# Expert unit early in ring place 4, memory and late keys inside the expert steps, half a down unit in the attention buffer

## The chip, the cores and the metric

One core of a Trainium2 chip runs the whole program. The metric is device microseconds of one execution, the median of the runs shown. TensorE (PE) multiplies, VectorE (DVE) and ScalarE (ACT) work elementwise, SP issues most DMAs, all through sixteen DMA engines. The granted clock is the share of TensorE's full rate (2.4 GHz; half is 1.2 GHz) that the chip allowed in a stretch.

## The reference

Two transformer blocks over 256 tokens of width 1024, all float32, one after the other. The first has a gated convolution branch and a differential attention branch, merged through `w_conv_out`, `w_attn_out` and `w_out`, and then a mixture of 32 experts. The second has four mixers, a cross attention to 256 memory tokens, and a convolutional feed-forward layer.

```python
merged = (gates[:, :, 0] * jnp.matmul(conv_out, w_conv_out[l])
          + gates[:, :, 1] * jnp.matmul(attn_out, w_attn_out[l]))
x = x + jnp.matmul(merged, w_out[l])
h2 = rms_norm(x, ffn_norm_g[l])
x = x + hierarchical_moe(h2, w_router_group[l], ..., w_gate_e[l], w_up_e[l], w_down_e[l])
...
# an expert, for the tokens routed to it
hid = jax.nn.silu(jnp.matmul(xb, w_g[e])) * jnp.matmul(xb, w_u[e])
return jnp.matmul(hid, w_d[e]) * wb[:, None]
...
# second block, cross attention
k, v = jnp.split(memn @ w_kv, 2, axis=-1)     # memn = rms_norm_2(mem, g_mem)
```

Each token picks one of four groups and two experts in it.

## The kernel before

The first block's dense part runs with weights that SP loads into a ring of six places of 2 MiB (`ring[0]` to `ring[5]`); where precision wants it, a weight or an activation is split by ScalarE into a rounded high part and by VectorE into the rest (`round_attn_out` and `rest_of_attn_out` for `w_attn_out`, `round_out` and `rest_of_out` for `w_out`). The high part of `w_attn_out` stands in place 4.

The experts run in eight steps of four (`expert_step`, two steps a turn). A step needs twelve units of 2 MiB: gate units 0 to 3, up units 4 to 7, down units 8 to 11, a down unit being half the rows of two experts. The weights of all 32 experts go through once. Eight places hold them, in the order 0 to 5, HS (the buffer of the normalized activations) and QVP (that of query, values and padding). TensorE tells `used[s]` when a place is read, SP waits for it and loads the next unit; `expert_unit` says which unit stands where. In step 0 unit 5 stands in two halves elsewhere (`spare`: the buffer `mrg` and a part of the constants), so place 4 and the others move up. SP carries out its list strictly in order, and a wait in it holds everything behind; the list of the first two steps is written out by hand in `first_turn`. In step 0 the first halves of units 9, 10 and 11 are loaded as soon as TensorE has read the first half of units 0, 1 and 2 (`half_used`), their second halves when the places are free.

Within a step TensorE multiplies the gathered rows by the gate units (part 0), by the up units (part 1), gathers the rows of the next step, turns the hidden activations, multiplies by the down units and adds the result up with a combine product.

The memory's keys and values for the second block are worked in. ScalarE issues the DMA of the 256 memory tokens into half of the attention buffer `att`, squares and scales them; TensorE turns them between attention outputs 4 and 5 (`turned_memory`, recorded at L727), ScalarE copies them into `qko`. Key columns 512 to 767 (`keys_w`) are loaded early into the constants' part, columns 768 to 1023 (`late_w`) into `big`. TensorE takes key heads 4 and 5 in chunks between the routing matmuls (`keys_by_chunks`, L921), and 6 and 7 ahead of part 1 of step 0 (`late_keys`, L1046). The values follow steps 0 and 1 (`memory_values`, L1169), the first four keys the second (`memory_keys`, L1183).

The signal `used[s]` is put onto a later matmul through the list `freed`: `tell(mm)` gives the next entry to that matmul. So a place is told free only when TensorE comes to the next matmul that tells.

The routing runs from L955 (logits) over VectorE (`member`), `scores` (positions, L734) and `gather` (L1031). The steps that follow are the twelve-unit loop at L554 and L557 on SP and L1111 and L1141 on TensorE.

## Time and profile before

| | us |
|---|---|
| runs | 1021.7, 1022.42, 1023.98 |
| median | 1022.42 |
| span of the profiled execution | 1020.2 |
| TensorE busy | 896.4 |
| VectorE busy | 455.0 |
| ScalarE busy | 377.9 |

The span runs from the first to the last instruction of the profiled execution; the time of a run holds also what lies before and behind it. The profile moved 305.48 MB by DMA. In the rows below, times count from the span's start; in a timeline row xN is the number of instructions that were merged, and in brackets stands the idle time before them with what ended it. The DMA share can be a little over 1, as packets are counted by their own durations.

### The profile page before, as it was taken

Reading aid. Unit: us, or ns where it says so; the run is one execution under the profiler, and the core shown is the slowest. Engines: PE = TensorE matmul, PEld = TensorE weight load, DVE = VectorE, ACT = ScalarE, POOL = GpSimd, SP = SyncE. Lnnn points to the kernel's source line nnn. Section 1 sums busy time; section 2 is a strip of 40 time slices with the busy share of each in tenths; the row PEclk is TensorE's granted clock in tenths of the full one; section 3 lists DMA queues with packets and bytes.
Section 4 is the critical chain, followed back from the end, with each engine's and each line's share of the span. In section 5 each row is a group of like instructions: output and inputs, shape, how many; then the busy total and the mean of one; then the engine's idle time right before and its main releaser. Section 6 shows DMA issues by size and latency. Waiting matters only on the chain.

```text
span 1020.2 us, 14548 instructions
## 1 busy us (share of the span) xinstructions
PE 896.4 (88%) x6120; PEld 660.8 (65%) x6120; DVE 455.0 (45%) x816; ACT 377.9 (37%) x592; POOL 13.2 (1%) x18
## 2 busy tenths in 40 slices
PE   7999999999888767668577766999999999999997
PEld 7989989854346322214122221488999999999886
DVE  6899767501010010101001010188666579888842
ACT  5569684310010100001000000348655766566632
POOL 1002000000000000000000000000100000000000
PEclk9999999999899978879887797999999999999999
DMA  9857867999999999999999999972524255654541
GB/s 332 283 211 141 289 230 298 393 407 428 416 409 428 421 427 422 428 424 429 427 419 429 422 429 424 402 282 83 183 97 155 88 164 195 202 179 166 188 184 42
DMA packets 80606, 305.48 MB, mean 299 GB/s; under 512 B 4259, under 2 KB 31012, under 8 KB 64930
## 3 DMA queue, kind: packets, MB, share of 16 engines
q1 hardware_dynamic: 76640, 298.82, 74.3%
q0 software_dynamic: 2448, 4.72, 2.6%
q10 hardware_dynamic: 1458, 1.07, 0.3%
q8 instruction: 45, 0.74, 0.3%
q14 instruction: 15, 0.12, 0.0%
HBM read 303.03 MB, written 1.05 MB: 298 GB/s over the span
## 4 chain that ended last, share of the span: by engine, by line
PE 64%; DMA 28%; DVE 4%; ACT 2%; SPq 1%; issue 1%; PEldq 0%; ACTq 0%; DVEq 0%
PE bank L1455 11%; DMA ring<-in_w_down_e_dram 9%; DMA ring<-in_w_gate_e_dram 9%; DMA ring<-in_w_up_e_dram 8%; PE bank L1111 7%; PE bank L1473 6%; PE bank L836 4%; PE bank L1335 3%; PE bank L1350 3%; PE bank L800 3%; PE bank L734 3%; PE bank L1169 3%; DMA qvpr<-in_w_down_e_dram 2%; PE bank L1141 2%; PE bank L707 2%; PE bank L987 2%
## 5 line engine op out<-in xcount | busy, mean ns | idle before, releaser
L1111 PE MATMUL bank<-ring,big 128*32 128x512 f32 x768 | 164.6, 709 | 79.1 <-DMA ring<-in_w_up_e_dram 41.7
L1111 PEld LDWEIGHTS bank<-ring,big 128*32 128x32 f32 x768 | 38.7, 127 | 197.2 <-issue 90.7
L356 DVE TENSOR_TENSOR ring_parts<-ring,ring_parts 128x2048 fp32r<-128x2048 f32 (+1 forms) x54 | 118.9, 2247 | 30.1 <-ACT ring_parts L348 29.7
L348 ACT ACTIVATE ring_parts<-ring 128x2048 fp32r<-128x2048 f32 (+1 forms) x53 | 96.7, 1874 | 47.5 <-DMA ring<-in_w_down_dram 21.5
L1455 PE MATMUL bank<-mrg_parts,ring_parts 128*128 128x256 f32 x640 | 82.3, 281 | 0.0
L2381 DVE TENSOR_TENSOR xT<-bank,xT 128x512 f32<-128x512 f32 x32 | 22.1, 691 | 131.0 <-PE bank L1155 131.0
L1455 PEld LDWEIGHTS bank<-mrg_parts,ring_parts 128*128 128x128 f32 x640 | 78.5, 189 | 0.0
L2338 DVE TENSOR_TENSOR big<-big,const 128x128 f32<-128x128 f32 x14 | 3.5, 289 | 153.5 <-PE bank L1098 153.5
L1111 PE MATMUL bank<-hs,big 128*32 128x512 f32 x128 | 69.9, 701 | 0.0
L1111 PE MATMUL bank<-qvpr,big 128*32 128x512 f32 x112 | 62.9, 716 | 1.1 <-DMA qvpr<-in_w_gate_e_dram 1.1
L1703 ACT ACTIVATE big<-bank 128x512 f32<-128x512 f32 x16 | 9.6, 597 | 138.3 <-PE bank L1031 138.3
L1141 PE MATMUL bank<-ring,big 128*32 128x512 f32 x336 | 44.6, 657 | 16.1 <-DMA ring<-in_w_down_e_dram 13.3
L2377 DVE TENSOR_TENSOR big<-bank,big 128x512 f32<-128x512 f32 x8 | 5.5, 691 | 117.2 <-PE bank L1111 117.2
L1473 PE MATMUL bank<-ring_parts,big_parts 128*128 128x512 f32 x176 | 54.5, 390 | 0.0
L1716 ACT ACTIVATE big<-bank 128x512 f32<-128x512 f32 x8 | 4.8, 597 | 129.8 <-PE bank L1111 129.8
L2069 DVE SCALAR_TENSOR_TENSOR big<-qvpr,par,big 128x256 f32<-128x256 f32 x120 | 48.0, 478 | 0.0
L1455 PE MATMUL bank<-qvpr_parts,ring_parts 128*128 128x256 f32 x320 | 44.9, 282 | 0.4 <-DVE qvpr_parts L2595 0.4
L1455 PEld LDWEIGHTS bank<-qvpr_parts,ring_parts 128*128 128x128 f32 x320 | 41.0, 190 | 0.6 <-DVE qvpr_parts L2595 0.6
L1141 PEld LDWEIGHTS bank<-ring,big 128*32 128x32 f32 x336 | 12.4, 119 | 42.6 <-issue 39.0
L1735 ACT ACTIVATE big<-bank 128x512 f32<-128x512 f32 x16 | 8.8, 595 | 81.7 <-PE bank L1141 71.5
L1473 PEld LDWEIGHTS bank<-ring_parts,big_parts 128*128 128x128 f32 x176 | 33.0, 188 | 7.1
L2616 DVE SCALAR_TENSOR_TENSOR att<-qvpr,par,att 128x256 f32<-128x256 f32 x88 | 35.8, 477 | 1.2 <-ACT att L1929 1.2
(458 smaller groups left out, 1658.4 us busy)
## 6 DMA issues: line engine op xcount, KB each, us to landing
ring<-in_w_up_e_dram SPq DMA_DIRECT2D x24, 2048.0 KB, 28.8
ring<-in_w_gate_e_dram SPq DMA_DIRECT2D x24, 2048.0 KB, 22.5
ring<-in_w_down_e_dram SPq DMA_DIRECT2D x17, 2048.0 KB, 20.9
ring<-in_w_in_dram SPq DMA_DIRECT2D x12, 2048.0 KB, 14.6
ring<-in_w_up_dram SPq DMA_DIRECT2D x22, 1024.0 KB, 6.7
ring<-in_w_down_e_dram SPq DMA_DIRECT2D x12, 1024.0 KB, 20.4
ring<-in_w_down_dram SPq DMA_DIRECT2D x5, 2048.0 KB, 8.0
ring<-in_w_out_dram SPq DMA_DIRECT2D x4, 2048.0 KB, 12.6
```

Of the source, the lines that this page charges most:

```text
L348: signal(act.activation(pairs[stage][u % 3][0][:, part], raws[stage][u % 3][:, part], ACT.Copy), stage + "_hi")
L356: signal(eng.tensor_tensor(lo[:, part], raws[stage][u % 3][:, part], hi[:, part].bitcast(F32), ALU.subtract), name)
L734: mm = pe.matmul(b[:, at:at + n], lhsT, rhs, start=first, stop=last)
L800: mm = pe.matmul(b[:, 0:T], w[:, k, P * m:P * m + P], x, start=(which == 0 and k == 0), stop=(which == 2 and k == 7))
L836: mm = pe.matmul(b[:, 0:T], w_k[:, P * m:P * m + P], x_k, start=(which == 0 and k == 0), stop=(which == 2 and k == 7))
L1111: mm = pe.matmul(bank[part][CAP * j:CAP * j + CAP, :], xeT[:, c, CAP * j:CAP * j + CAP], w[j][c], start=(c == 0), stop=(c == DC - 1))
L1141: mm = pe.matmul(bank[2 + half][CAP * j:CAP * j + CAP, :], hidT[:, 2 * u + c, CAP * j:CAP * j + CAP], w[j // 2][:, j % 2, c, 512 * half:51 ...
L1169: mm = pe.matmul(bank[t][:, :], qko[:, k * T + P * t:k * T + P * t + P], w[:, k], start=(k == 0), stop=(k == 7))
L1455: mm = pe.matmul(b[:, T * m:T * m + T], w[:, k, a, P * m:P * m + P], x[:, k * T:k * T + T], start=(which == 0 and k == 0), stop=(which == ...
L1473: mm = pe.matmul(bank[PLACE[("dn", 2 * t + half)][0]][:, :], x[k // 2][:, at:at + P], w[:, k % 4, 512 * half:512 * half + 512], start=Fals ...
L2069: ins = dve.scalar_tensor_tensor(out=y[m], in0=rows[:, m, j:j + T], scalar=col("taps", CW * m + j), in1=y[m], op0=ALU.mult, op1=ALU.add)
L2616: ins = dve.scalar_tensor_tensor(out=y, in0=up_x[:, q, j:j + T], scalar=col("ff_taps", 3 * chunk + j), in1=y, op0=ALU.mult, op1=ALU.add)
```

## The change

- The high part of `w_attn_out` goes to the HS buffer's first half and to `att`; its second and third rounding come later in ScalarE's order. Place 4 is told free during the variance sums, and unit 4 is loaded there ahead of the second half of `w_out`.
- The second spare half is loaded early, where the keys were; the keys' two loads move behind the values' in step 0.
- The memory tokens stand in `qko`; they are turned ahead of part 1 of step 0 and copied within that step.
- The half of down unit 9 that belongs to its first expert goes into `att`; the halves that follow move up by one, so that places 2 and 3 have room for the second half of the first values and for keys 512 to 767.
- Key heads 4 and 5 follow the first values; 6 and 7 stand ahead of part 1 of step 1.
- `scores` may now carry a free signal, on all but the last of its matmuls.

```diff
 attn_hi, attn_lo = parts["vtok"], parts["qko"][:, 8 * T:12 * T]
+ao_hi = [parts["hT"][:, 0:1024], parts["hT"][:, 1024:2048], parts["att"][:, 2048:3072], parts["att"][:, 3072:4096]]
...
 spare = [mrg[:, :], const[:, TABLES:CWID]]
+down_first = att[:, 2048:4096]
...
-LATE_KEYS = (6, 7)
-memtok = att[:, 2048:4096].rearrange("p (t d) -> p t d", t=TT)
+memtok = qko[:, 0:2048].rearrange("p (t d) -> p t d", t=TT)
+MEM_BANKS = (2, 3, 5, 6)
...
 keys_w = spare[1].rearrange("p (k n) -> p k n", k=8)
-late_w = big[:, 1536:3584].rearrange("p (k n) -> p k n", k=8)
+keys_slot = expert_slots[3][:, 2048:4096].rearrange("p (k n) -> p k n", k=8)
+value_low = expert_slots[3][:, 0:2048].rearrange("p (k n) -> p k n", k=4)
+value_high = expert_slots[2][:, 2048:4096].rearrange("p (k n) -> p k n", k=4)
...
         sp.dma_start(u512(ring[PLAIN_AT[i]]), src).then_inc(plain_landed[i], 16)
-    for i, last in ((1, ("gt", 11)), (0, ("gt", 11)), (3, ("gt", 11)), (None, ("gt", 11)), (2, ("gt", 15))):
+    def load_pre(i, last):
         arrive(sp, last)
-        if i is None:
-            sp.dma_start(keys_w, w_xkv[:, :, 512:768]).then_inc(S["keys_early"], 16)
-            continue
...
+    load_pre(1, ("gt", 11))
+    load_pre(0, ("gt", 11))
...
+    def down_weights(u, j):
+        return w_d[0, (u - 8) // 2, (u - 8) % 2][:, j]
     def first_turn():
+        load_spare(1)
+        load_pre(2, ("gt", 15))
+        load_unit(0, 4)
+        load_pre(3, ("gt", 11))
...
         load_unit(0, 1)
-        load_unit(0, 4)
-        sp.wait_ge(S["merged"], 8)
-        sp.dma_start(late_w, w_xkv[:, :, 768:1024]).then_inc(S["keys_in"], 16)
+        sp.wait_ge(S["mem_step"], 2)
...
         load_unit(0, 7)
-        for i in range(3):
+        sp.dma_start(down_first, down_weights(9, 0)).then_inc(S["down_early"], 16)
+        for i, (u, j) in enumerate(((9, 1), (10, 0), (11, 0))):
             sp.wait_ge(S["half_used"], i + 1)
-            w = w_d[0, (i + 1) // 2, (i + 1) % 2]
-            sp.dma_start(expert_slots[i][:, 0:2048], w[:, 0]).then_inc(S["down_early"], 16)
-        sp.wait_ge(S["keys_read"], 1)
-        load_spare(1)
+            sp.dma_start(expert_slots[i][:, 0:2048], down_weights(u, j)).then_inc(S["down_early"], 16)
         sp.wait_ge(S["half_used"], 4)
-        sp.dma_start(expert_slots[3][:, 0:2048].rearrange("p (k n) -> p k n", k=4),
-                     value_weights(0, slice(0, 4))).then_inc(S["value_early"], 16)
...
+        sp.dma_start(value_low, value_weights(0, slice(0, 4))).then_inc(S["value_early"], 16)
+        for s, u in ((0, 10), (1, 11)):
+            sp.wait_ge(used[s], 2)
+            sp.dma_start(expert_slots[s][:, 2048:], down_weights(u, 1)).then_inc(landed[s], 16)
+        sp.wait_ge(used[2], 2)
+        sp.dma_start(value_high, value_weights(0, slice(4, 8))).then_inc(landed[2], 16)
+        sp.wait_ge(used[3], 2)
+        sp.dma_start(keys_slot, w_xkv[:, :, 512:768]).then_inc(landed[3], 16)
+        sp.wait_ge(S["spare_used"], 1)
+        sp.dma_start(keys_w, w_xkv[:, :, 768:1024]).then_inc(S["keys_in"], 16)
+        for u in range(EUNITS):
+            load_unit(1, u)
+        s, turn = value_unit(1)
+        sp.wait_ge(used[s], turn + 1)
+        sp.dma_start(u512(expert_slots[s]), value_weights(1, slice(0, 8))).then_inc(landed[s], 16)
...
         b = begin(pe, use)
-        for at, n, lhsT, rhs, first, last in parts:
+        for i, (at, n, lhsT, rhs, first, last) in enumerate(parts):
             mm = pe.matmul(b[:, at:at + n], lhsT, rhs, start=first, stop=last)
+            if i < len(parts) - 1:
+                tell(mm)
...
     split_gates(3, (0,))
+    freed.append(used[4])
...
-        pe.wait_ge(S["mem_root"], 6)
-        for i in range(4):
-            turn(("mT", i), [(c * T + t * P, memtok[:, t, (2 * i + c) * P:(2 * i + c + 1) * P])
-                             for c in range(2) for t in range(TT)])
-    def keys_by_chunks(m, ks):
-        for k in ks:
...
-            mm = pe.matmul(b[:, 0:T], keys_w[:, k, P * (m % 4):P * (m % 4) + P], qko[:, k * T:k * T + T],
-                           start=(k == 0), stop=(k == 7))
...
-    w_hi, w_lo = u1024(ring_r[4]), u1024(ring_r[1])
+        pe.wait_ge(S["mem_step"], 6)
+        for i, at in enumerate(MEM_BANKS):
+            for c in range(2):
+                for t in range(TT):
+                    mm = pe.transpose(bank[at][:, c * T + t * P:][:, 0:P],
+                                      memtok[:, t, (2 * i + c) * P:(2 * i + c + 1) * P], ident)
+            mm.then_inc(S["mem_step"], 1)
+    w_lo = u1024(ring_r[1])
     for ms in (range(4),) + tuple((m,) for m in range(4, 8)):
-        if ms[0] == 5:
-            turned_memory()
-        for which, (w, x) in enumerate(((w_hi, attn_hi), (w_lo, attn_hi), (w_hi, attn_lo))):
+        for which, x in enumerate((attn_hi, attn_hi, attn_lo)):
...
     freed.append(used[HS])
-    keys_by_chunks(4, range(4))
...
         scores(use, [(0, NE, C(a), mem[t], i == 0, i == len(terms) - 1) for i, (a, t) in enumerate(terms)])
-    keys_by_chunks(4, range(4, 6))
...
     gather(range(4))
-    keys_by_chunks(4, range(6, 8))
-    def late_keys():
-        pe.wait_ge(S["keys_in"], 16)
-        for i, m in enumerate(LATE_KEYS):
+    def two_keys(w, at):
+        for i in range(2):
             for k in range(8):
-                mm = pe.matmul(bank[2 + i][:, 0:T], late_w[:, k, P * i:P * i + P], qko[:, k * T:k * T + T],
+                mm = pe.matmul(bank[at + i][:, 0:T], w[:, k, P * i:P * i + P], qko[:, k * T:k * T + T],
...
             if part and first and step == 0:
-                for use in (("kx", 4), ("kx", 5), ("cnt", 0)):
-                    copied(pe, use)
-                late_keys()
+                copied(pe, ("cnt", 0))
+                turned_memory()
+            if part and first and step == 1:
+                pe.wait_ge(S["keys_in"], 16)
+                pe.wait_ge(S["keys_out"], 2)
+                two_keys(keys_w, 2)
...
                                    xeT[:, c, CAP * j:CAP * j + CAP], w[j][c], start=(c == 0), stop=(c == DC - 1))
-                    if c == DC - 1 and free[j] is not None:
-                        mm.then_inc(free[j], 1)
+                    if c == DC - 1:
+                        mm.then_inc(S["spare_used"] if free[j] is None else free[j], 1)
...
                         mm.then_inc(S["half_used"], 1)
-                    if first and (step, part, c, j) == (0, 0, 4, 0):
-                        mm.then_inc(S["keys_read"], 1)
...
                     gather(range(4, 8))
-                    keys_by_chunks(5, range(8))
         if not last:
+            if first and step == 0:
+                pe.wait_ge(S["mem_out"], 8)
...
         pe.wait_ge(S["y_out"], n * 2 + 1)
-        if first and step == 0:
-            pe.wait_ge(S["keys_out"], 2)
+        if first and step == 1:
+            pe.wait_ge(S["keys_out"], 4)
...
         for u in range(0 if last else 2):
-            pair = [unit(8 + 2 * u + r) for r in range(2)]
-            w = [slot[:, :].rearrange("p (j c n) -> p j c n", j=2, c=2) for slot, _ in pair]
+            if first and step == 0:
+                if u == 0:
+                    pe.wait_ge(S["down_early"], 64)
+                    slot, free = unit(8)
+                    parts_ = [[slot[:, 0:2048], slot[:, 2048:]], [down_first, expert_slots[0][:, 0:2048]]]
+                    pair = [(None, free), (None, None)]
+                else:
+                    for s in range(2):
+                        pe.wait_ge(landed[s], 48)
+                    parts_ = [[expert_slots[1 + r][:, 0:2048], expert_slots[r][:, 2048:]] for r in range(2)]
+                    pair = [(None, used[0]), (None, used[1])]
+            else:
+                pair = [unit(8 + 2 * u + r) for r in range(2)]
+                parts_ = [[slot[:, 0:2048], slot[:, 2048:]] for slot, _ in pair]
+            w = [[half_[:, :].rearrange("p (c n) -> p c n", c=2) for half_ in two] for two in parts_]
...
                                        hidT[:, 2 * u + c, CAP * j:CAP * j + CAP],
...
             pe.wait_ge(S["value_early"], 16)
-        pe.wait_ge(landed[s], 16 * (turn + (2 if s < PRELOADED else 1)))
-        w = u512(expert_slots[s])
+            pe.wait_ge(landed[2], 48)
+            w = [value_low[:, k] for k in range(4)] + [value_high[:, k] for k in range(4)]
+        else:
+            pe.wait_ge(landed[s], 16 * (turn + (2 if s < PRELOADED else 1)))
+            w = [u512(expert_slots[s])[:, k] for k in range(8)]
...
         pe.wait_ge(S["vx_full"], 2 * u + 2)
-        pe.sem_inc(used[s], 1)
+        pe.sem_inc(used[2 if u == 0 else s], 1)
+        if u == 0:
+            pe.wait_ge(landed[3], 48)
+            two_keys(keys_slot, 2)
+            pe.wait_ge(S["keys_full"], 2)
+            pe.sem_inc(used[3], 1)
...
         a, b = AO_PARTS[i]
-        signal(act.activation(ring_r[4][:, 1024 * a:1024 * b], ring[1][:, 1024 * a:1024 * b], ACT.Copy), "out_hi")
+        dst = parts["hT"][:, 0:2048] if a == 0 else ao_hi[a]
+        signal(act.activation(dst, ring[1][:, 1024 * a:1024 * b], ACT.Copy), "out_hi")
...
     gates(14, 1)
-    round_attn_out(1)
     gates(15, 1)
-    round_attn_out(2)
...
         move(("aT1", h), sq[:, 512 * h:512 * h + KEPT_W], KEPT_W)
+    round_attn_out(1)
+    round_attn_out(2)
...
     for t in range(TT):
-        signal(act.activation(qko[:, D * t:D * t + D], memtok[:, t], ACT.Square, accum_out=mem_sq[:, t:t + 1]), "mem_root")
+        if t:
+            act.wait_ge(S["mem_step"], t)
+        signal(act.activation(pad[:, 0:D], memtok[:, t], ACT.Square, accum_out=mem_sq[:, t:t + 1]), "mem_step")
...
     round_out(0, 1)
-    for i in range(4):
-        b = arrive(act, ("mT", i))
-        for c in range(2):
-            ins = act.activation(qko[:, (2 * i + c) * T:(2 * i + c + 1) * T], b[:, c * T:c * T + T], ACT.Copy,
-                                 scale=col("g_mem", 2 * i + c))
-            if c:
-                emptied(ins, ("mT", i))
-            else:
-                signal(ins, "act_step")
...
         rows_in(i)
-    for m in range(4, 6):
-        move(("kx", m), att[:, (8 + m) * T:(9 + m) * T], T)
     act.wait_ge(S["rounds"], 1)
+    def keys_evicted(first, at):
+        for i in range(2):
+            act.wait_ge(S["keys_full"], first - 4 + i + 1)
+            act.activation(att[:, (8 + first + i) * T:(9 + first + i) * T], bank[at + i][:, 0:T], ACT.Copy).then_inc(S["keys_out"], 1)
...
         if first and step == 0:
-            for i, m_ in enumerate(LATE_KEYS):
-                act.wait_ge(S["keys_full"], i + 1)
-                act.activation(att[:, (8 + m_) * T:(9 + m_) * T], bank[2 + i][:, 0:T], ACT.Copy).then_inc(S["keys_out"], 1)
+            act.wait_ge(S["mem_step"], 10)
+            for i, at in enumerate(MEM_BANKS):
+                for c in range(2):
+                    act.activation(qko[:, (2 * i + c) * T:(2 * i + c + 1) * T], bank[at][:, c * T:c * T + T], ACT.Copy,
+                                   scale=col("g_mem", 2 * i + c)).then_inc(S["mem_out"], 1)
+        if first and step == 1:
+            keys_evicted(6, 2)
...
                            ACT.Copy).then_inc(S["vx_out"], 1)
+        if half_turn == 0:
+            keys_evicted(4, 2)
     for j in range(2):
-        act.wait_ge(S["keys_full"], 3 + j)
+        act.wait_ge(S["keys_full"], 5 + j)
```

## Rows read from the trace of the kernel before

**Rows 1.** Stretches: length, busy us (instructions) by engine, granted TensorE clock, DMA share, GB/s.
```profile
143.00:158.00 15.00, 15.00 (x120) 14.63 (x119) 10.48 (x22) 14.75 (x25) 0.00 (x0) 1.00 0.01 4
...
160.00:200.00 40.00, 39.06 (x306) 35.75 (x308) 24.93 (x81) 12.14 (x16) 0.00 (x0) 0.96 1.00 413
...
170.00:174.00 4.00, 3.66 (x29) 3.43 (x29) 2.41 (x7) 1.06 (x1) 0.00 (x0) 1.00 1.06 372
...
200.00:202.40 2.40, 2.40 (x24) 1.85 (x17) 0.00 (x0) 0.00 (x0) 0.00 (x0) 1.00 0.51 96
...
224.00:230.00 6.00, 5.30 (x48) 4.42 (x52) 0.69 (x1) 1.68 (x3) 0.00 (x0) 1.00 1.02 372
...
260.00:270.00 10.00, 6.26 (x44) 1.53 (x40) 1.58 (x5) 0.87 (x2) 0.00 (x0) 0.80 0.98 406
...
300.00:600.00 300.00, 216.84 (x1303) 87.90 (x1302) 22.45 (x46) 20.58 (x39) 0.00 (x0) 0.85 1.01 425
```

**Rows 2.** The chain that ended last: start us, us, what.
```profile
263.96 23.23 DMA qvpr<-in_w_down_e_dram
...
624.50 29.64 DMA ring<-in_w_down_e_dram
```

**Rows 3.** Timeline of SP, 60 to 230 us: start us, us, engine line op out<-in xcount.
```profile
123.68 1.21 SPq L540 DMA_DIRECT2D ring<-in_w_out_dram  x1
...
158.67 0.34 SPq L554 DMA_DIRECT2D ring<-in_w_gate_e_dram  x1
...
166.24 8.70 SPq L554 DMA_DIRECT2D ring<-in_w_gate_e_dram  x3
...
184.77 0.33 SPq L569 DMA_DIRECT2D mrg<-in_w_up_e_dram  x1
...
191.16 0.33 SPq L554 DMA_DIRECT2D hs<-in_w_up_e_dram  x1
...
200.63 1.28 SPq L585 DMA_DIRECT2D ring<-in_w_down_e_dram  x3
...
223.97 0.81 SPq L554 DMA_DIRECT2D ring<-in_w_gate_e_dram  x2
```

**Rows 4.** Timeline of TensorE, 140 to 255 us.
```profile
152.02 1.97 PE L727 MATMUL bank<-const,att 128*128 128x128 f32 x16
...
190.15 2.27 PE L921 MATMUL bank<-qvpr,const 128*128 128x256 f32 x8
...
192.26 1.20 PE L734 MATMUL bank<-big,const 128*128 128x32 f32 x10
...
196.98 3.64 PE L1111 MATMUL bank<-ring,big 128*32 128x512 f32 x32
...
209.56 7.17 PE L1046 MATMUL bank<-qvpr,big 128*128 128x256 f32 x32
```

**Rows 5.** Timeline of VectorE, 140 to 255 us.
```profile
152.92 0.42 DVE L2195 TENSOR_TENSOR big<-bank,big 128x256 f32<-128x256 f32 x1
...
190.70 0.41 DVE L2306 SCALAR_TENSOR_TENSOR big<-big 128x32 f32<-128x32 f32 x2
...
193.15 0.48 DVE L2321 TENSOR_TENSOR big<-big,const 128x128 f32<-128x128 f32 x2
```

**Rows 6.** Timeline of ScalarE, 118 to 161 us.
```profile
121.35 1.05 ACT L1611 ACTIVATE ring_parts<-ring 128x1024 fp32r<-128x1024 f32 x1
...
136.29 0.38 ACT L1499 ACTIVATE qvpr<-bank 128x256 f32<-128x256 f32 x1 [0.27 <-PE bank L734]
...
144.39 1.05 ACT L1651 ACTIVATE qvpr<-att 128x1024 f32<-128x1024 f32 x1
...
153.67 3.00 ACT L1673 ACTIVATE qvpr<-bank,par 128x256 f32<-128x256 f32 x8
```

**Rows 7.** DMA, 139 to 140 us by queue (packets, MB, share); issue of the memory tokens.
```profile
q10 hardware_dynamic: 19, 0.08, 19.4%
...
att<-in_mem_dram ACTq DMA_DIRECT2D x1, 1024.0 KB, 10.6
```

78 lines of the change are left out of this document (24 added, 54 removed).

## The prediction

> **What bounds the kernel now.** I read four views in this order: the slices of the page, the chain that ended last, the table of busy time by stretches, and then the timelines of SP, TensorE, ScalarE and VectorE around the start of the experts.
>
> The table by stretches shows three regimes [rows 1]. From 300 to 600 us the sixteen DMA engines are full at 425 GB/s while TensorE is busy 217 of 300 us: the expert weights set the time. From 143 to 158 us the opposite holds: TensorE 15.00 of 15.00, DMA 4 GB/s. Between them, 160 to 200 us, the DMA runs at 413 GB/s, and then there is a hole, 96 GB/s from 200.00 to 202.40. The chain says the same: a down unit landing at 287.19 holds TensorE, and so does the last one, 29.64 us of DMA up to 654.14 [rows 2]; behind it stands a stage that this change leaves alone. So the end moves by what moves in the stream of weights, and a byte loaded into an idle stretch counts only if the stream then has no other hole to fall into. The question is where the buffers are full.
>
> The SP timeline answers it [rows 3]. After the queue passes 158.67 (place 1 freed by the attention output), SP sends units 1 and 4, the late keys and unit 8, then units 0, 2 and 3 by 174.94, spare half 0 at 184.77 and unit 7 at 191.16. The next issue is at 200.63, when TensorE has read the first half of units 0 to 3. Then all eight places, the first spare half, and two key pieces are loaded: 16 + 1 + 2 = 19 MiB. From there no weight goes out before TensorE consumes one: this is the hole. A DMA issued into it takes about 1.8 us to show (200.63 to 202.4), so the full stream starts at 202.4 with 19 MiB behind it.
>
> **The early unit.** At 425 GB/s, 1 MiB takes 2.47 us. SP now sends unit 4 right behind the first half of w_out, which goes at 123.68, at about 124.5 (place 4 is told free with the variance sums, ahead of the last gates); it and one spare half take the place of the keys, and the idle stretch [rows 1] takes them: about 2 MiB more are loaded before 158 us than now. Taken alone that is 2 x 2.47 = 4.9 us. But the places are the limit. After: eight places 16, two spare halves 2, the half unit in the attention buffer 1, again 19 MiB at the point where TensorE must read before SP may go on. What was gained is given back as idle: from 159.3 only units 1, 8, 0, 2, 3 are due, 10 MiB, 24.7 us from about 161, done by 185.8; spare half 0 waits for its issue at 185.4, and unit 7 waits for place HS. I cost the early load at nothing, and the time of the start is set by HS.
>
> **When HS comes free.** Now it is told by the first key matmul at 190.15 [rows 4] and SP issues at 191.16. That matmul is gone; the semaphore goes onto the second position matmul, which waits for the membership from VectorE, whose two last instructions start at 190.70 and last 0.41 [rows 5]. With everything shifted by the 0.65 us found below, the membership is there at 191.76, the positions start at 191.85 instead of 192.26, the HS signal comes near 192.2 and unit 7 goes at 192.5. SP's order then has unit 7 and the 1 MiB down half: 3 MiB from 194.3 to 201.7. On TensorE the gather now waits for four more key matmuls behind the pick, which VectorE has at 193.63 (193.15 + 0.48); without them it starts as soon as the pick is there, near 193.1 in the new times. The gather's 1.8 us, ScalarE's copy of the rows and 0.2 of passing put the first experts at 195.75 instead of 196.98, and 3.6 us later, at 199.35, the first half is read [rows 4, 5]. Its successors need an issue by 199.9, so that holds. The stream is full from 201.7, not 202.4: -0.7 us.
>
> **The shift upstream.** Two rounding copies of w_attn_out move from the gate matmuls' shadow (at 121 and 124 us) to just before the four o1 copies. The nearest row is one of them, 1.05 us [rows 6]; two take 2.0. The o1 copies now run at TensorE's pace, the last from 136.29 to 136.67; behind the roundings they start at 136.3 and go at the pace of the eight memory copies, 3.00/8 = 0.375 us, ending at 137.8: +1.1. All of ScalarE's chain (squares, logarithm, exponential, attn_hi, memory squares at 144.39, the first rounding of w_out) is later by that, plus some 0.15 because the second memory square now waits for the first: +1.25. The rounding feeds a subtraction on VectorE, which stands ahead of the attention gate products; product 1 (152.92 + 0.42 [rows 5]) frees the bank of attention output 5, so that starts at 154.65. Now TensorE fills this gap with sixteen turns of the memory, 152.02 to 153.99 [rows 4]. Taking them out, 1.9 us, is hidden by the bank wait, and the sum is 154.65 - 153.99 = +0.65. Bounds: 0 if the o1 squares hide it, 1.25 if TensorE follows ScalarE throughout. The eight memory copies, 3.00 us, vanish from ScalarE, which is why the merged roundings after them don't add to it.
>
> **Keys and memory inside the steps.** Eight chunk matmuls of the first key head, the sixteen of the second and the thirty-two records of the late keys (7.17 us) leave the first step [rows 4]; in come sixteen turns (1.9), eight ScalarE copies (3.0, under the next 7 us of matmuls), and twice 7.1 us of keys, behind the first memory values and inside step 1. The cover is the weights: step 1 in the trace waits for a down unit until 287.19. I step the schedule through: with 9 MiB of small pieces and 24 of step 1 from 201.7, the load of (1,8) is due at 264.7 and place 4 is free at about 259.6, a margin of 2.9 us after the 1.8 of latency; every other place is earlier. If that cover were gone, 7.1 us of keys would count in full.
>
> Two holes go. Now SP waits until 223.97 for part 1 of step 0, and the stream sags to 372 GB/s from 224 to 230: (425 - 372) x 6 / 425 = 0.75 us. It sags to 406 from 260 to 270, again behind TensorE: 0.45 us [rows 1]. In the new order TensorE is 8 us earlier at the first and 2.4 us at the second, so both should close: -1.2. Bounds: 0 and -1.2.
>
> Against this, both key pieces have 256 columns, rows of 1 KB, and now load in the full stretch; before they fell into time that the places wasted. The late keys show the price: 372 GB/s from 170 to 174 [rows 1], (425 - 372) x 4 / 425 = 0.5 us. Two of them: +1.0; bounds 0.5 (they mix with larger rows) and 1.0. The page "DMA: Bandwidth & Descriptors" of the Trainium skill (Specifications) puts the limit for line rate at 512 B, by which 1 KB rows would cost nothing and the sum would be 1.0 us lower; the trace has 53 GB/s less under them, so the trace decides.
>
> **Sum.** -0.7 - 1.2 + 1.0 = -0.9 us, say -1.0. The profiled span is 1020.2, the runs' median 1022.42 stands 2.2 us over it; the part outside the span stays, so 1021.4.
>
> **The rivals.**
> - *The early unit arrives in full*: -4.9, 1017.5 us. It needs the stream busy from 159 to 202 without a hole. For it speaks the idle 15 us; against it the count of places. Chance 0.08.
> - *All sag is TensorE's*. From 202.4 to 286.8 go 33 MiB, 34.6 MB, 81.4 us at 425, and took 84.4. If, besides the holes above, all 3.0 us but the 0.5 us of the value pieces close: -0.7 - 2.5 + 1.0 = -2.2, 1020.2 us. Chance 0.15.
> - *The memory tokens come late* (slower). They leave on ScalarE's queue, now behind the two roundings, at about 135.5, some 2 us later than now, and SP's queue holds 4 MiB more. Beside unit 6 that queue got 19.4% of the engines, and the tokens needed 10.6 us [rows 7]. ScalarE must have them by 145.5; nothing of its order, the w_out roundings, the attention outputs and the routing, passes that wait. Each us beyond delays HS by one. At 1/5 until SP's queue is empty near 147 they land at 148: +2.5 - 1.0 = +1.5, 1023.9 us; beyond 146.5 the change loses. Against it: at that time the second half of w_out with its 2 KB rows is in front, not a unit of 16 KB rows, and tokens of 4 KB should get more than half. Chance 0.17.
> - *TensorE goes cold in the routing* (slower). The keys that leave filled 190.15 to 197; without them TensorE waits for membership and pick for about 1.1 us in 3. The granted clock in the trace falls behind such thin stretches: 0.96 over 160 to 200, 0.80 over 260 to 270 [rows 1]. At half rate the gather and the first half, 1.8 + 3.6 us, take up to 5.4 us longer; 0.6 us is slack, and I take one third to two thirds: +1.2 to +3.0, 1022.6 to 1024.4. The page "TensorE: Matmul & The Clock Gate" of the Trainium skill (What's actually happening) says that activity is what releases the throttle, which speaks against taking this filler out; the rows agree only that thin stretches cost clock. Chance 0.1.
>
> **Numbers.** The forecast has 0.5. A measurement of this kernel can tell about 0.2%, 2.04 us, from no change. Faster by more than that: the first rival, two thirds of the second, 0.05 of the forecast: 0.23. Slower: some of the third and fourth's upper ends and the forecast's edge, 0.18. Same: 0.59. The range runs from the first rival to the upper end of the fourth, 1017.5 to 1024.4; the forecast's own is 1020.2 to 1022.6.
>
> **What would show it.** Right: DMA near zero from about 147 to 159, idle again between the spare half and unit 7 (about 189 to 194), no hole at 200 but a full stream from 201.7, no sag at 224 or 262, the expert matmuls starting near 195.7, the last down unit 1 us earlier. Wrong: no idle before unit 7 (the first rival), ScalarE waiting on a DMA at 145.5 (the third), a granted clock of 0.5 at 194 to 198 (the fourth), or a new wait of SP for place 2, 3 or 4 in step 1, which would cost what it lasts.

## The result, and the profile after

The changed kernel takes 1024.24 us in the median (1022.7 to 1029.36, 13 runs) against 1022.23 (1020.55 to 1024.16, 13 runs) for the kernel before on the same chip: a ratio of 1.0028 with a 95% interval of 1.0016 to 1.0040. It is slower, by 2.0 us between the medians and by 0.28%, 2.9 us, by the ratio, which goes by all runs; 1.0 us less was forecast. Every ratio below is likewise taken against runs of the kernel before on the same chip. The profiled span is 1022.4 us (before 1020.2); the last down unit of the expert steps lands at 656.35 us (before 654.14 [rows 2]), so all of the 2.2 us lies in the stream of weights.

The stretches of after; columns as in [rows 1].

```profile
143.00:158.00 15.00, 13.28 (x105) 12.87 (x104) 10.55 (x22) 12.98 (x19) 0.00 (x0) 1.00 0.35 147
160.00:200.00 40.00, 35.89 (x293) 32.72 (x292) 24.86 (x81) 12.04 (x16) 0.00 (x0) 0.96 0.86 353
...
184.00:194.00 10.00, 6.91 (x54) 6.48 (x53) 6.58 (x41) 6.01 (x9) 0.00 (x0) 0.91 0.54 171
200.00:202.40 2.40, 2.40 (x24) 1.86 (x16) 0.00 (x0) 0.00 (x0) 0.00 (x0) 1.00 0.79 191
216.00:224.00 8.00, 7.30 (x68) 5.02 (x72) 0.69 (x1) 1.68 (x3) 0.00 (x0) 1.00 1.05 371
224.00:230.00 6.00, 5.16 (x46) 2.06 (x38) 0.10 (x1) 1.08 (x2) 0.00 (x0) 1.00 1.08 414
260.00:270.00 10.00, 10.00 (x66) 6.92 (x62) 1.56 (x5) 1.64 (x4) 0.00 (x0) 1.00 0.99 416
...
300.00:600.00 300.00, 218.52 (x1304) 90.24 (x1302) 22.48 (x46) 19.50 (x37) 0.00 (x0) 0.85 1.00 422
```

What was loaded early (147 GB/s where [rows 1] has 4) is given back, 353 GB/s against 413 from 160 to 200 us, and above all as idle time at 184 to 194 us (171 GB/s), as forecast. The kernel before has there:

```profile
184.00:194.00 10.00, 9.39 (x60) 8.93 (x59) 5.66 (x36) 6.05 (x9) 0.00 (x0) 0.83 1.00 422
```

The two sags close (414 and 416 against 372 and 406), and the key loads sag instead (371). From 300 to 600 us, 3 GB/s of 425 are missing, which is 2.1 us over that stretch, nearly the whole loss of the profile. Counted in bytes and at 425 GB/s, the stream is only 0.1 us behind that of the kernel before at 300 us and 2.7 us behind at 350 us.

After, the timelines of SP and of TensorE around the routing, to be held against [rows 3, 4].

```profile
184.69 0.33 SPq L572 DMA_DIRECT2D mrg<-in_w_up_e_dram  x1
191.76 0.33 SPq L557 DMA_DIRECT2D hs<-in_w_up_e_dram  x1
...
200.50 1.28 SPq L593 DMA_DIRECT2D ring<-in_w_down_e_dram  x3
```

```profile
153.71 0.50 PE L934 MATMUL bank<-qvpr_parts,hs_parts 128*128 128x256 f32 x2 [1.72 <-DVE big L2205]
...
191.09 1.30 PE L737 MATMUL bank<-big,const 128*128 128x32 f32 x10 [2.15 <-DVE big L2316]
192.72 3.44 PE L1022 MATMUL bank<-big,att 128*128 128x128 f32 x16 [0.33 <-DVE big L2331]
196.84 3.64 PE L1101 MATMUL bank<-ring,big 128*32 128x512 f32 x32 [0.69 <-ACT big L1702]
```

The kernel before has the gather, in rows that [rows 4] leaves out:

```profile
194.24 1.95 PE L1031 MATMUL bank<-big,att 128*128 128x128 f32 x16
```

TensorE stands idle for 2.15 us ahead of the positions. The gather behind takes 3.44 us, not the 1.8 of the forecast; the first experts start at 196.84 instead of 195.75, and the issue that ends the hole goes at 200.50 (before 200.63), not 199.35. The 0.7 us are gone.

After, the chain that ended last from step 1's last down unit on; then, of the kernel before, rows of the same chain beyond those in [rows 2], TensorE's timeline at part 0 of step 2, and SP's at its next issue.

```profile
262.91 24.32 DMA qvpr<-in_w_down_e_dram
287.37 5.40 PE bank L1143 x32
...
327.67 8.87 PE bank L1101 x64
...
379.98 7.92 PE bank L1101 x54
...
627.84 28.51 DMA ring<-in_w_down_e_dram
```

```profile
287.33 3.70 PE bank L1141 x32
...
376.63 8.90 PE bank L1111 x54
```

```profile
325.97 7.17 PE L1111 MATMUL bank<-ring,big 128*32 128x512 f32 x64 [1.98 <-issue]
```

```profile
333.05 2.02 SPq L557 DMA_DIRECT2D ring<-in_w_down_e_dram  x4
```

The unit lands at the same time. Then two pieces, of the same 32 matmuls (the down pair) and the same 64 (part 0 of step 2), are 1.70 us longer each, and SP's issue moves from 333.05 to 336.45.

Stretches of after with TensorE alone (length, PE busy, PEclk, DMA share, GB/s), and SP's row of after.

```profile
192.00:196.00 4.00, 3.67 (x20) 0.57 0.86 291
287.00:293.00 6.00, 5.34 (x32) 0.72 1.05 386
327.00:337.00 10.00, 9.33 (x69) 0.83 0.86 364
...
334.00:340.00 6.00, 6.00 (x56) 1.00 0.65 212
```

```profile
336.45 2.12 SPq L560 DMA_DIRECT2D ring<-in_w_down_e_dram  x4
```

Before, the same stretch and its first two microseconds.

```profile
334.00:336.00 2.00, 0.50 (x6) 1.00 0.95 381
334.00:340.00 6.00, 3.31 (x22) 0.81 0.98 407
```

Each mean below 1 is a mixture of the two levels, 1.2 and 2.4 GHz. At 334 to 340 us 212 GB/s flow where the kernel before has 407: (407 - 212) x 6 / 425 = 2.8 us of stream. In the profile this hole alone is more than the 2.2 us lost.

### The profile page after: what moved, and what is told of

It is laid out like the page before. It is cut to its first block, busy times and chain, and to the rows that moved or that the text cites. A ratio compares the mean times of both kernels' runs of the same rounds, so it can differ in the third digit from the quotient of the medians.

```text
span 1022.4 us, 14541 instructions
## 1 busy us (share of the span) xinstructions
PE 894.3 (87%) x6120; PEld 662.7 (65%) x6120; DVE 455.6 (45%) x816; ACT 378.4 (37%) x592; POOL 13.2 (1%) x18
## 4 chain that ended last, share of the span: by engine, by line
PE 62%; DMA 27%; DVE 4%; ACT 4%; issue 1%; SPq 1%; ACTq 0%; DVEq 0%
PE bank L1460 11%; DMA ring<-in_w_gate_e_dram 9%; DMA ring<-in_w_down_e_dram 8%; PE bank L1101 8%; DMA ring<-in_w_up_e_dram 7%; PE bank L1478 6%; PE bank L841 4%; PE bank L1345 3%; PE bank L1360 3%; PE bank L805 3%; PE bank L1174 3%; PE bank L737 2%; DMA qvpr<-in_w_down_e_dram 2%; PE bank L1143 2%; PE bank L980 2%; PE bank L1254 2%
## 5 line engine op out<-in xcount | busy, mean ns | idle before, releaser
L1101 PE MATMUL bank<-ring,big 128*32 128x512 f32 x768 | 159.7, 704 | 74.3 <-DMA ring<-in_w_up_e_dram 35.6
L1143 PE MATMUL bank<-ring,big 128*32 128x512 f32 x328 | 46.1, 678 | 19.2 <-DMA ring<-in_w_down_e_dram 17.1
```

The costliest lines, as they stand in the source:

```text
L1101: mm = pe.matmul(bank[part][CAP * j:CAP * j + CAP, :], xeT[:, c, CAP * j:CAP * j + CAP], w[j][c], start=(c == 0), stop=(c == DC - 1))
L1143: mm = pe.matmul(bank[2 + half][CAP * j:CAP * j + CAP, :], hidT[:, 2 * u + c, CAP * j:CAP * j + CAP], w[j // 2][j % 2][:, c, 512 * half:51 ...
```

## The experiments

Two theories. **Routing**: the key matmuls that the change takes out of the routing kept TensorE's clock up. **Start of step 2**: behind step 1's downs, TensorE's chain has no slack before SP must issue, and a halved clock there opens the hole. Rivals are in the expectations. Idle matmuls, or filler, are matmuls of constants whose result nobody reads; each number below that stands ahead of a bracket is the ratio to the kernel before, and the bracket its 95% interval.

**The change once more.** No edit.

> The changed kernel once more, beside the three kernels of this call. Both theories: 1.002 to 1.003 against the kernel before. Theory C (the cold routing, new from the profiles of the changed kernel and of its three variants): without the key matmuls TensorE waits about 2.2 us for the membership, its clock is halved for 3.4 to 6.8 us somewhere between 192 and 202, the first half of units 0 to 3 is read later, and the stream has 0 to 1.2 MiB less at 215 us than in the kernel before; so at 215 us this profile should show 56.1 to 57.4 MiB moved, against 57.3 before. Theory A (the pinch alone): the same bytes as before at 215 us, and the loss at 324 to 346.

1.0038 [1.0023, 1.0052]. This execution went cold (to half the clock) earlier and for longer, already in the positions:

```profile
191.26 2.35 PE L737 MATMUL bank<-big,const 128*128 128x32 f32 x10 [1.51 <-DVE big L2316]
193.53 3.75 PE L1022 MATMUL bank<-big,att 128*128 128x128 f32 x16
```

The same program takes 1.30 or 2.35 us for the same ten matmuls: a single profile is one draw. The issue that ends the hole goes at 203.59 here, and 56.1 MiB are moved by 215 us against 57.3 in the kernel before, the lower end of what was expected: 3.0 us of stream. Then the hole at the start of step 2 takes 2.6 us more.

**A warm down pair, in the changed kernel.** Seven idle matmuls stand in TensorE's wait for down units 10 and 11.

```diff
+                        if first and step == 1 and u == 1:
+                            keep_busy(bank[0], 7)
                         pair = [unit(8 + 2 * u + r) for r in range(2)]
```

> The changed kernel with seven filler matmuls on TensorE in step 1, where it waits 3.5 us for down units 10 and 11. Theory A (the pinch): the loss is made behind the last down unit of step 1. Its landing (287.2 in both traces) starts a chain on TensorE alone, down pair, combine, second values, first keys, part 0 of step 2, and only the end of that lets SP load on; half clock after the 3.5 us wait and again in part 0 lengthens it by 1.7 us each, and the DMA stream has a hole of 3.0 us from 334 to 340. Then the fillers keep the clock in the down pair: part 0 ends 1.7 us earlier, the hole shrinks to 1.3 us, ratio to before about 1.001. Theory B (the stream's own cost): the 2 us are the two key loads of 1 KB rows and the idle before unit 7, whatever TensorE does later; the ratio stays 1.0028.

1.0010 [0.9999, 1.0021]: most of the loss goes, though the intervals still overlap. 334 to 340 us runs at 406 GB/s, although the routing was cold (clock 0.51 from 192 to 202 us). The cold routing costs by itself in this execution: the issue behind it goes at 203.50, 3.3 us of stream are missing by 300 us, none more by 350 us, and the span is 1023.1 us.

**A warm start of step 2, in the changed kernel.** Four idle matmuls behind `memory_keys()`.

> The changed kernel with four filler matmuls on TensorE behind the first keys, where its sequencer reads the number of turns for some 1.9 us ahead of part 0 of step 2. Theory A: part 0 of step 2 keeps the full clock, 7.2 instead of 8.9 us, the hole at 334 shrinks by 1.7 us, ratio to before about 1.001. Theory B: 1.0028 as without them.

1.0012 [1.0000, 1.0023], with 302 GB/s at 334 to 340 us: between the change and the kernel before, and not clearly apart from either.

**The kernel before with a later start of step 2.** Eight idle matmuls in that place.

> The kernel before with eight filler matmuls, about 3.5 us, behind the first keys; half of it lies under the 1.9 us in which the sequencer reads the number of turns, so part 0 of step 2 starts some 1.6 to 2 us later. Theory A: the kernel before has no slack at this place (SP's issue at 333.05 was just in time), so the stream gets a hole there: 1.3 to 2.0 us slower, 1.0013 to 1.002. Theory B: the weights' stream hides it, 1.000.

1.0000 [0.9989, 1.0011], although its profile has the hole (195 GB/s at 334 to 340 us). So that hole in one profiled execution does not prove a longer median. The slower time that the first theory asked for, 1.0013 to 1.002, did not come; but the run doesn't settle it, as the idle matmuls also keep part 0 at full rate (7.07 us). SP's issue goes at 335.99, no later than in a profile of the kernel before with part 0 at half rate (335.95, in the run with a warm down pair alone).

**The values ahead of step 1's downs, in the changed kernel and in the kernel before.** Loads and matmuls of the second values and the first four keys, in that order; the part of the edit on TensorE:

```diff
                 pe.wait_ge(S["hidT"], n + 1)
+                if first and step == 1:
+                    memory_values(1)
+                    memory_keys()
                 pe.wait_ge(S["y_out"], n * 2 + 1)
```

> The changed kernel with the second values and the first keys, weights and matmuls, moved ahead of the down pairs of step 1: SP loads them before units 8 to 11, TensorE and ScalarE do them after the hidden activations are turned. Theory A: 28 us of TensorE's work leave the chain between the last down unit of step 1 and part 0 of step 2, SP is freed about 10 us before the stream needs it, no hole at 334, 2.8 us faster than the changed kernel: ratio to before 0.9995 to 1.0003. Theory B: nothing in the loads changes but their order, 1.0028.

> The kernel before with one part added that the change does not have: the second values and the first four keys, their loads and their work, stand ahead of step 1's down units instead of behind them, so that the hole at the start of step 2 (part 0 of step 2 in time or not) cannot open. The routing is that of the kernel before. Theory (the pinch at 333 is a part of the changed kernel's loss, and the kernel before stands at its edge): 324 to 346 us runs at 420 to 425 GB/s in the profile, ratio 0.998 to 1.000, and the version is a candidate to beat both. Rival (the pinch costs the kernel before nothing): 1.000 to 1.001; with the extra work ahead of the downs showing as a new hole around 290, above 1.001.

Changed kernel 1.0015 [1.0004, 1.0026], kernel before 1.0004 [0.9994, 1.0014]. The hole is closed in both (423 and 421 GB/s), but in the latter 310 to 320 us drops to 326 GB/s, as the units behind now wait. It wins nothing there.

**Filler in the routing.** Idle matmuls: four behind the turns, one ahead of the pick, one behind the gather; then the same with the values ahead. The first of the three places:

```diff
             freed.append(used[HS])
+            keep_busy(begin(pe, ("pos", 0)), 4)
             pe.wait_ge(S["member"], 2)
```

> The changed kernel with fillers in the routing: four matmuls between the turns of the normalized activations and the positions, one ahead of the pick, one ahead of the first experts. Theory C: full clock from 192 to 202, the first experts start near 195.5, the stream is full from 201.7, 0.3 to 1 MiB more at 215 us than in the changed kernel; 1 to 1.8 us faster than it in the mean, ratio to before about 1.001. Theory A: the routing doesn't matter, same time as the changed kernel.

> Both together: the second values and first keys ahead of the down pairs of step 1, and the fillers in the routing. If theories A and C each hold a part of the loss: no hole at 324 to 346, full clock in the routing, ratio to before 0.998 to 0.9995, the only one of these that is faster than before. If A alone: as the run with values ahead, 1.0000 to 1.0015. If C alone: as the run with fillers.

1.0020 [1.0008, 1.0032] and 1.0016 [1.0006, 1.0025]. The gather is back at 1.95 us, and the first experts start at 196.60 and 196.64; but HS, now told behind the fillers, sends unit 7 at 192.88 and 192.93, one microsecond later than in the changed kernel. Filler alone wins nothing in the changed kernel that can be told from 1.0028 or, with the values ahead, 1.0015.

**Signal on the first filler.** With the values ahead, and without:

```diff
-            freed.append(used[HS])
-            keep_busy(begin(pe, ("pos", 0)), 4)
+            b = begin(pe, ("pos", 0))
+            pe.matmul(b[:, 0:T], ident, const[:, 0:T], start=True, stop=True).then_inc(used[HS], 1)
+            keep_busy(b, 3)
```

> The changed kernel with values ahead of the downs and filler matmuls in the routing (as an earlier run), and in addition the free signal of place HS on the first filler matmul right behind the turns instead of on the second position matmul. Theory (HS sets when unit 7 goes, and the idle time before it is lost): unit 7 is issued near 190.9 instead of 192.9, the stretch 184 to 194 moves 0.3 MiB more at best, and the ratio falls from 1.0016 to 1.0005 to 1.0010. Rival (the places are full before TensorE's first half is read either way, so the signal only moves the idle time): no difference, 1.0012 to 1.0020.

> The changed kernel with filler matmuls in the routing and HS told by the first of them, the values left behind the downs where the change has them. Together with the runs at 1.0016 (values ahead and fillers), 1.0020 (fillers alone) and 1.0000 (values ahead, fillers and early signal) it separates the signal from the order of the values. If the effects add, the signal is worth 0.0016 and this run stands at 1.0004; the hole at 334 to 340 us should still be there, since it comes from the work behind step 1, and if that hole costs in full it stands at 1.001 to 1.002.

1.0000 [0.9991, 1.0010] and 1.0014 [1.0004, 1.0024]. Unit 7 goes at 189.53 in the first and at 191.86 in the second, whose profile is 1 us later at the routing. The second still has the hole (221 GB/s at 334 to 340 us).

**The kernel before with a bare routing.** First key head 4's matmuls were moved behind the second gather; then seven of the eight were left out; then idle matmuls were put in their places. In all three HS is told by the second position matmul, as in the changed kernel. The second edit at the routing (key head 4 is left with one eighth of its sum):

```diff
             freed.append(used[HS])
-            keys_by_chunks(4, range(4))
...
-            keys_by_chunks(4, range(4, 6))
...
-            keys_by_chunks(4, range(6, 8))
+            keys_by_chunks(4, range(1))
```

> The kernel before with one part of the change alone: the eight matmuls of key head 4 leave the routing and stand behind the second gather of the first step; nothing else moves (the free signal of place HS rides on the positions, as in the changed kernel). Theory C: the routing is thin as in the changed kernel, the clock is halved between 191 and 200, the stream's start is late by up to 1.2 MiB, 0.5 to 1.8 us slower, 1.0005 to 1.0018. Theory A: the first experts start 1.3 us earlier and the time is the same or 0.5 us less.

> The kernel before with seven of the eight matmuls of key head 4 left out (so that this head's keys are one eighth of the sum), the remaining one behind the first gather, and the free signal of HS on the second position matmul, as in the changed kernel. Nothing is put in their place, and no load is moved. Theory (the key matmuls kept TensorE's clock up through the routing): granted clock 0.5 in a stretch within 188 to 200 us, gather above 3 us instead of 1.95, first issue behind the routing later than 200.6 by 0.5 to 3 us, and a ratio of 1.0005 to 1.002 although the kernel does less. Rival (the matmuls only cost their time): the first issue is 1 us earlier, ratio 0.999 to 1.000.

> As the run of the kernel before with key head 4's seven matmuls left out of the routing (ratio 1.0022), but with seven matmuls of the same shape, on constants and without use, in their places; HS is still told by the second position matmul, and key head 4 is still one eighth of its sum. Theory (what counts is that TensorE is at work there, not whose data it multiplies): gather 1.95 us, no granted clock of 0.5 behind 192, back to 0.9995 to 1.0007. Rival (the later signal of HS, or the key matmul left behind the gather, made the loss): the ratio stays at 1.0015 to 1.003.

1.0055 [1.0039, 1.0071]; 1.0022 [1.0011, 1.0033]; 1.0000 [0.9987, 1.0014]. The first doesn't isolate the routing: its second spare half waited for the later key matmuls (issued at 210.43, before 207.06), which is a stall of its own. The other two do. TensorE's rows in the second, then in the third:

```profile
190.74 1.30 PE L734 MATMUL bank<-big,const 128*128 128x32 f32 x10 [2.15 <-DVE big L2306]
192.37 3.47 PE L1031 MATMUL bank<-big,att 128*128 128x128 f32 x16 [0.33 <-DVE big L2321]
```

```profile
188.90 1.89 PE L759 MATMUL bank<-const 128*128 128x256 f32 x8
191.22 1.30 PE L734 MATMUL bank<-big,const 128*128 128x32 f32 x10 [0.43 <-DVE big L2310]
...
193.31 1.95 PE L1034 MATMUL bank<-big,att 128*128 128x128 f32 x16
```

No load was moved; less work makes the kernel 0.22% slower, and work without a use undoes it. So the matmuls were worth some 2.2 us by TensorE being at work, whatever they computed; the two intervals just overlap. But the second's issue goes early (200.17) in its profile, where 0.5 to 3 us of delay were expected, and its missing bytes lie at 334 to 340 us (208 GB/s).

**A warm down pair without the filler, a warm down pair alone.** The seven idle matmuls in the kernel before with the bare routing, and in the kernel before itself.

> As the run of the kernel before with key head 4's seven matmuls left out of the routing (ratio 1.0022), with seven idle matmuls in the wait before the second pair of down units of step 1, so that this pair runs at the full clock. It tells apart where the 2.2 us go. If at the start of step 2, where that run's profile has its hole (part 0 of step 2 late by 1.3 us and more behind the slow down pair): the down pair takes 3.7 us, 334 to 340 us runs above 380 GB/s, ratio 1.0000 to 1.0008. If in the routing itself, whose cold stretch does not lie alike in every execution: ratio stays at 1.0015 to 1.003 although the hole is closed.

> The kernel before with nothing but the seven idle matmuls in the wait ahead of the second down pair of step 1. Where the pair's clock is halved in many executions of the kernel before, as it is in the profiles of two kernels that take the same time as it, this takes that away: ratio 0.998 to 0.9995, the fastest version. Where the profile of the kernel before (pair 3.70 us, no hole at 334 to 340) is the usual case, there is nothing to win: 0.9995 to 1.0005. In both the pair takes 3.7 us and 324 to 346 us runs at 410 to 425 GB/s.

1.0000 [0.9989, 1.0010] and 0.9996 [0.9986, 1.0006]. Warming the pair takes the whole loss of the bare routing away, though the routing in that profile is cold (gather 3.76 us), and gives the kernel before nothing that can be told. So the two theories are not rivals: the loss that comes from leaving the matmuls out can be won back at the start of step 2. How the bare routing should lead to a cold pair, 90 us later, is not shown. The pair goes cold behind a warm routing as well: 5.01 us with the idle matmuls in the keys' places, and 5.04 us in the run with a later start, whose code up to there is that of the kernel before.

**Both mended, in the changed kernel.** Filler, signal on its first matmul, and the warm down pair.

> The changed kernel with filler matmuls in the routing, HS told by the first of them (1.0014 so far), and the seven idle matmuls ahead of the second down pair of step 1. Theory (the routing and the slow down pair are the loss; the rest of the change does as forecast): what warming the pair gave the changed kernel, 0.0018 to 0.0028, comes off: 0.9988 to 0.9998. Rival (the two are one loss that is only taken away once): 1.0005 to 1.0015, and then 1 MiB is missing elsewhere in the profile.

0.9995 [0.9986, 1.0004]. Its rows of TensorE and of SP:

```profile
195.79 3.64 PE L1105 MATMUL bank<-ring,big 128*32 128x512 f32 x32 [0.25 <-ACT big L1708]
...
199.44 1.28 SPq L593 DMA_DIRECT2D ring<-in_w_down_e_dram  x3
```

These are the forecast's 195.75 and 199.35 to the tenth.

**The early unit.** The changed kernel with unit 4 loaded behind unit 1 again.

```diff
                 load_pre(2, ("gt", 15))
-                load_unit(0, 4)
...
                 load_unit(0, 1)
+                load_unit(0, 4)
```

> The changed kernel with one edit: unit 4 of step 0 is loaded behind unit 1, where the kernel before loads it, and not ahead of the second half of w_out. Theory (the places are the limit: what is loaded early comes back as idle time before unit 7): the early unit is worth nothing, the stretch 184 to 194 is busy again, unit 7 goes at the same 191.8 and the stream starts at the same 202, so the ratio to the kernel before stays at that of the changed kernel, 1.0028 to 1.0040, and 0.3 us of w_out's earlier landing may even be won. Rival (the early unit arrives in full and something else loses more): it is worth 1 MiB, 2.5 us, and the ratio rises to 1.0053 to 1.0065.

1.0038 [1.0025, 1.0051], as the change; the rival, 1.0053 or more, is out. 184 to 194 us is busy again:

```profile
184.00:194.00 10.00, 6.93 (x58) 0.99 0.99 393
```

**Key loads with 2 KB rows.** The version with values ahead and early signal, each load taking half of the rows of 512 columns.

> The version with values ahead, fillers and the early signal (ratio 1.0000) with the two 1 MiB key loads taken as rows of 2 KB (half of the rows of both column ranges in each load) instead of rows of 1 KB, so that key heads 4 to 7 are made from mixed-up columns; the bytes, the order and every wait are the same. Theory (1 KB rows cost 53 GB/s of 425 while they move, 0.5 us for each load): 216 to 224 us runs at 390 to 425 GB/s instead of 364, the stream is 0.3 to 0.4 MiB further at 230, ratio 0.9990 to 0.9995. Rival (the price of a row's size is hidden, or the sag is not the rows'): 216 to 224 stays below 380, ratio 0.9997 to 1.0003.

0.9994 [0.9984, 1.0003] against 1.0000 [0.9991, 1.0010]: not told apart by time. The eight microseconds of the sag, with 1 KB rows and then with 2 KB rows (later by the 2.9 us of its later start, 202.10 against 199.24):

```profile
216.00:224.00 8.00, 7.30 (x70) 4.12 (x73) 0.00 (x0) 1.68 (x3) 0.00 (x0) 1.00 1.08 364
```

```profile
218.00:226.00 8.00, 7.30 (x70) 4.71 (x72) 0.43 (x1) 1.68 (x3) 0.00 (x0) 1.00 1.03 386
```

(425 - 364) x 8 / 425 = 1.15 us against 0.73: of the sag, 0.4 us is the row size; the rest stays with 2 KB rows. It is not the draw of one execution: counted from 16.76 us behind the issue that ends the hole, the eleven profiles with 1 KB rows in this order have 361 to 366 GB/s over 8 us, this one 386.

**The hole against the clock.** For each profile, the time of the down pair (32 matmuls), of part 0 of step 2 (64 matmuls), and the GB/s from 334 to 340 us. Then, in us of stream at 425 GB/s, the bytes that it is behind the profile of the kernel before at 300 us, and what it falls behind from 300 to 350 us; and how much later its last down unit lands. The ratio is that of the kernel, over its runs.

| kernel | pair us | part 0 us | GB/s | behind at 300 us | 300 to 350 us | last unit later by | ratio |
|---|---|---|---|---|---|---|---|
| before | 3.70 | 7.17 | 407 | 0 | 0 | 0 | 1 |
| changed, warm pair | 3.70 | 7.17 | 406 | 3.3 | -0.1 | 3.0 | 1.0010 |
| before, warm pair | 3.64 | 8.89 | 253 | 0.2 | 2.0 | 1.6 | 0.9996 |
| changed, both mended | 3.70 | 8.87 | 249 | -0.6 | 2.3 | 1.0 | 0.9995 |
| changed, unit 4 late | 5.40 | 7.17 | 339 | 1.2 | 0.9 | 3.4 | 1.0038 |
| before, idle matmuls for keys | 5.01 | 8.87 | 231 | -1.0 | 2.6 | 0.8 | 1.0000 |
| before, keys left out | 5.40 | 8.87 | 208 | -0.4 | 2.6 | 1.5 | 1.0022 |
| changed | 5.40 | 8.87 | 212 | 0.1 | 2.6 | 2.2 | 1.0028 |
| changed, once more | 5.40 | 8.87 | 325 | 3.3 | 2.6 | 5.4 | 1.0038 |

Within one execution the clock of these two pieces goes with the hole, part 0's most. The two amounts add up to the lateness of the last unit within 0.8 us (unit 4 late: 1.3). So in these executions the time is lost at two places, up to 3.3 us behind the routing and up to 2.6 us at the start of step 2, and either can stand alone.

Three kernels as fast as the kernel before show the hole too; but those executions were themselves 0.8 to 1.6 us later than the profiled one of the kernel before, which has neither loss. For the routing there are more profiles to compare. Six have the changed routing without filler (the changed kernel twice, and with the warm pair, the warm start, the values ahead, unit 4 late): the issue that ends the hole goes at 200.50 to 203.59, 202.1 in the mean. Four have the routing of the kernel before (itself, and with the later start, the values ahead, the warm pair): 199.74 to 200.68, 200.4 in the mean. Of these 1.7 us, 0.3 lie ahead of the routing. How often each piece runs at half rate over the executions of one kernel, and so how the 0.28% divides between the two places, stays open: but for the changed kernel, each was profiled once.

## Why the prediction was wrong

- **The places are the limit; the early load is worth nothing**: right. 184 to 194 us is in large part idle, and without the early load the ratio can't be told apart (1.0038 against 1.0028 and 1.0038).
- **The shift upstream, +0.65**: too large. Attention output 5 starts at 153.71 behind 1.72 us of idle time, 0.3 us ahead of the turns' end in [rows 4], not at 154.65, so the shift lies below the forecast's lower bound of 0; HS is told 0.7 us earlier than forecast for it (unit 7 at 191.76, not 192.5). The forecast started the two roundings behind the copies at 134.3; they run from 133.75, and the o1 copies behind them end at 136.85, not 137.8. The memory tokens leave at 133.27, ahead of the roundings and not at 135.5 behind them, and made nobody wait (first square at 144.56), so that rival is out.
- **First experts at 195.75, stream full from 201.7, -0.7**: this is the first step that failed. Its 1.8 us for the gather came from a row at 2.4 GHz, and what had kept TensorE at work ahead of that row was the work being taken out. In the changed kernel's two profiles the gather takes 3.44 and 3.75 us, and the issue forecast for 199.35 goes at 200.50 and 203.59 (before 200.63): instead of 0.7 us won, nothing in one and 3.0 us lost in the other by 215 us. Leaving out the matmuls alone costs 0.22%, 2.2 us. With idle matmuls and the signal early, the experts start at 195.79: the step's arithmetic held, its clock did not. The forecast had the cold routing as its fourth rival, at a chance of 0.1. Its +1.2 to +3.0 us were added to the forecast's -1.0, so its time was 0.2 to 2.0 us above the kernel before; the measured 2.0 between medians and 2.9 by the ratio stand at and beyond that upper end, and a part of them arises at a place that this rival doesn't have.
- **The two sags close, -1.2**: right, 414 and 416 GB/s.
- **The key loads, +1.0**: right in sum, (425 - 371) x 8 / 425 = 1.0 us, though only some 0.4 of it is shown to be the row size. Sags and key loads together were forecast at -0.2; by bytes, after falls 0.2 us behind from 215 to 300 us. By the rule of the page "DMA: Bandwidth & Descriptors" of the Trainium skill (Specifications), 1 KB rows would cost nothing; the traces don't agree (361 to 366 GB/s, 386 with 2 KB rows).
- **The cover is the weights; what stands behind 287 us changes nothing**: this is the second step that failed. The steps were checked for place and time up to the landing at 287.19 and not behind it. There the profile of the kernel before has little slack: SP's issue at 333.05 is followed by 381 GB/s at 334 to 336 us, and the changed kernel's at 336.45 by 212 at 334 to 340. Warming the pair lowered the ratio each time by about as much: from 1.0028 and 1.0038 to 1.0010 in the changed kernel, from 1.0014 to 0.9995 with filler and signal in place, from 1.0022 to 1.0000 with the keys left out. In the kernel before it gave nothing that can be told (0.9996), though its pair can go cold too. The page "TensorE: Matmul & The Clock Gate" of the Trainium skill (HAM oscillation — how this bites in real kernels) says that a wait for a DMA between batches of matmuls lets the throttle fall back, so that the next batch starts cold. The trace agrees: after 3.49 us of wait the pair takes 5.40 us, after 1.77 us 3.70. In the ten profiles with 2.99 to 6.05 us of wait there it takes 5.01 to 5.40 us, and with filler in the wait 3.64 to 3.70. (The margin of the step that loads unit 8 of step 1, 264.7 - 259.6 - 1.8, is 3.3 us and not the 2.9 stated; the unit is issued at 260.95, and nothing hangs on it.)

With both mended, the changed kernel stands at 0.9995, 0.5 us faster than before; the forecast's 1.0 us lies within the interval, and so does no gain at all. No version beats the kernel before by more than this measurement can tell.

## What to carry to other kernels

Before work is taken out of a thin stretch, ask what it did for TensorE's clock: durations read from rows behind it may hold only while it stands there. Idle matmuls where the engine would wait anyway cost nothing that could be told here (1.0000 in place of the keys, 0.9996 in the wait for the down units), unless a signal waits behind them. Follow the schedule past the point where it is hidden, up to the next issue that must come in time, and read its margin there. One profile is one draw: the rows that a forecast is built on are one, too. Judge a hole of 2 us by the runs, and by several kernels of the same speed.

## What the runs showed of the hardware that was not expected

The same 64 matmuls of part 0 behind the same idle time of 1.94 to 2.10 us took 7.17 us in five profiles and 8.87 to 8.89 in eight, and the changed kernel's own two profiles had the positions at 1.30 and 2.35 us. The kernel before's profile has a granted clock of 0.50 from 188.0 to 190.8 us; the run with a later start, whose code is the same up to there, has 1.00, and its issue goes at 199.74 instead of 200.63. The rows from which the forecast worked out the routing were such a draw. The runs of the changed kernel spread over 1022.7 to 1029.36, those of the kernel before over 1020.55 to 1024.16. The page "TensorE: Matmul & The Clock Gate" of the Trainium skill (What's actually happening) says that the number of cold matmuls at the start of one kernel varies from run to run; here it varies in the middle, too.
